# Group norm behind the scan: variance spread to every lane by the head's ones, root over all channels

## Chip, cores, metric

The kernel runs on one core of one Trainium2 chip. The metric is the device time of one execution in microseconds (us). Before the change: median 2129.03 us of three runs (2128.38 to 2130.15).

## What is computed

The reference is one layer of a hybrid encoder trunk for two request groups (1024 prompt tokens, 64 sample tokens): an RMS norm, one input projection, three mixers side by side (RWKV-7 time mixing with 8 heads of 64, sliding-window attention, cross-attention into 256 memory tokens), gated branch projections, an output projection, then a gated MLP with a causal convolution of width 3. The change touches only the end of the RWKV mixer, behind its scan:

```python
mean = jnp.mean(o, axis=-1, keepdims=True)              # over the 64 channels of a head
var = jnp.mean(jnp.square(o - mean), axis=-1, keepdims=True)
o = ((o - mean) * lax.rsqrt(var + GN_EPS)).reshape(B, T, RWKV_W) * ln_g + ln_b
bonus = jnp.sum(rh * kh * r_k, axis=-1, keepdims=True) * vh
o = (o + bonus.reshape(B, T, RWKV_W)) * g               # g = sigmoid(xg) @ g2
```

## The kernel before

Activations lie feature-major: channels on the 128 partitions, tokens along the free axis. Tokens go in three groups of 384, 384 and 320 (`GROUPS`). 512 RWKV channels are four tiles m of 128 partitions, so a tile holds two heads.

Dense work is a list of units (`dense_units`, L132). A unit is one weight tile: `kt` k-tiles, and for each three matmuls in fp32r (hi x hi, L301; lo x hi, L302; hi x lo, L303). ScalarE (ACT) rounds the raw weight to `w_hi` (L319), VectorE (DVE) subtracts to get `w_lo` (L469), and TensorE (PE) waits for `w_lo` of its unit. Both splits of unit u+2 are issued while unit u runs. The raw weights come by SP's DMA queue into a ring of four (L239). Two PSUM banks take the sums in turn: a unit may begin when the bank of the unit two before has been read, for a gate unit by ACT's tanh (L333), for a branch unit by DVE (L508), followed by the addition of L551. Gate units have eight k-tiles (two halves of 12 matmuls), branch units four (12 matmuls).

The order of the whole is written by hand (`in_order`, L2113). Every engine runs the same list of steps, and after each step issues a fixed number of dense half units. Behind the scan stand the six steps s0 to s5 of the norm (`post_pe`, `post_dve`, `post_act`, `post_sync`), with 1, 1, 2, 1, 1, 1 half units after them (`RECURRENCE_HALVES`, L2110). Instructions of one engine run in this order, so a late instruction holds up the dense work that stands behind it. On DVE the order inside a unit is: first the reads of the previous unit's bank (L508), then, behind the first half if there are two, the split of unit u+2 (L469), then L551.

The norm before, for one group:

- s0: PE sums each head (four f32 products with `ones_head`, L1969, into the four banks of `pp`); DVE centres `o` (L1999) and makes r*k*r_k in `rk` (L2001); ACT squares (L2039).
- s1: PE sums the squares of all four tiles into one bank `p_row` through the tables `to_rows2` (L1974): each head's variance comes to stand in rows, tile m in the 32 partitions `ROWS[m]`. Then four products of `rk` with `ones_head` (L1978). DVE adds the epsilon (L2005) and multiplies the sums of `rk` by v (L2008). ACT starts the root: Ln, then Exp (L98, L100), each with a table load.
- s2: DVE refines the root with three passes over 384 columns (L106, L108, L110).
- s3: PE spreads the root back to all channels with four products from 32 rows (L1984, table `from_rows2`); DVE applies it with `ln_g` (L2015), then adds `ln_b` and the bonus (L2020).
- s4: PE makes the gate g from the low-rank factor (L1988); DVE multiplies (L2026); ACT rounds to `oa_hi` (L2045).
- s5: DVE makes `oa_lo` (L2030).

`post_sync` (L1945) waits on SP's queue until the scan is done and then loads the two tables again with eight DMAs (`load_tables`, L1364), since the tables lie in memory that the scan uses. The weights that SP loads stand behind it.

Of the kernel before, what the change touches and what calls it, by code (L numbers as in the profile page):

```python
# [30 lines left out]
ALU = mybir.AluOpType  # L31
AX = mybir.AxisListType

P = 128
# [17 lines left out]
GN_EPS = 64e-5  # L52
# [34 lines left out]
def vec(c, name, i=0, n=1):  # L87
    a = VEC[name][0] + i
    return c.vecs[:, a:a + n]


ROOT = 6
# [10 lines left out]
def rsqrt_dve(dve, xs, t, y, done, n):  # L103

    dve.wait_ge(done, n + 2)
    dve.tensor_tensor(t, xs, y, ALU.mult).then_inc(done, 1)  # L106
    dve.wait_ge(done, n + 3)
    dve.scalar_tensor_tensor(t, t, -0.5, y, ALU.mult, ALU.mult).then_inc(done, 1)  # L108
    dve.wait_ge(done, n + 4)
    dve.scalar_tensor_tensor(y, t, 1.5, y, ALU.add, ALU.mult).then_inc(done, 1)  # L110
# [1250 lines left out]
ROWS = [slice(32 * m, 32 * m + 32) for m in range(4)]  # L1361


def load_tables(sp, c, to_rows, from_rows):  # L1364

    for m in range(4):
        sp.dma_start(to_rows[:, :, ROWS[m]], c.a["to_rows"][:, 0:4, ROWS[0]]).then_inc(c.S["tables"], 16)
        sp.dma_start(from_rows[ROWS[m], :], c.a["from_rows"][ROWS[0], m, :]).then_inc(c.S["tables"], 16)
# [142 lines left out]
def prep_pe(pe, c, g):  # L1511
    S, T = c.S, GROUPS[g][1]
    col = slice(0, T)

    def product(m, lhs, rhs):
        pe.matmul(c.pp[:, m, col], lhs, rhs, start=True, stop=True).then_inc(S["prod"], 1)

    pe.wait_ge(S["tan"], 10 * g + 1)
    pe.wait_ge(S["exps"], 9 * (g + 1))
    pe.wait_ge(S["pt_read"], 9 * (g + 1))  # L1520
    for n in range(8):
        rows, cols, _, _ = decay_or_rate(c, g, n)
        if n >= 4:
            pe.wait_ge(S["tan"], 10 * g + 2 + n - 4 + 1)
        product(n % 4, c.lora[rows, 0, cols], c.ar[rows, X_WA, col])
        if n == 3:
            yield
    yield
    pe.wait_ge(S["tables"], 128 * (2 * g + 1))
    pe.wait_ge(S["kk_sq"], g + 1)  # L1530
    for m in range(4):
        mm = pe.matmul(c.p_row[:, col], c.to_rows[:, m, :], c.kk_sq[:, m, col], start=(m == 0), stop=(m == 3))
    mm.then_inc(S["rows"], 1)
    yield from idle(6)
    pe.wait_ge(S["kk_y"], ROOT * (g + 1))
    pe.wait_ge(S["tan"], 10 * (g + 1))
    for m in range(4):
        product(m, c.from_rows[ROWS[m], :], c.r_y[ROWS[m], col])
    yield
    yield  # L1540
# [403 lines left out]

def post_sync(sp, c, g):  # L1945
    S = c.S
    sp.wait_ge(S["solve_read"], 3 * c.pair_of[g][1])
    sp.wait_ge(S["osum"], min(6 * (g + 1), N_CHUNKS))
    sp.wait_ge(S["state"], min(6 * (g + 1), N_CHUNKS))
    load_tables(sp, c, c.to_rows2, c.from_rows2)  # L1950
    yield from idle(3)
    if g == LAST:
        for dst, src in (("o_rp", c.state[(N_CHUNKS - 1) % 2]), ("o_rs", c.state[N_CHUNKS % 2])):
            for e in range(2):
                sp.dma_start(c.a[dst][H[e], :, H[e]], src[H[e], :, :]).then_inc(S["stored"], 16)
            yield
    else:
        yield from idle(2)
    yield from idle(POST_STEPS - 5)


def post_pe(pe, c, g):
    S, T = c.S, GROUPS[g][1]
    col, o = slice(0, T), c.ar[:, X_O, :]
    done = min(6 * (g + 1), N_CHUNKS)
    pe.wait_ge(S["o_read"], done)
    pe.wait_ge(S["state"], done)
    for m in range(4):
        pe.matmul(c.pp[:, m, col], c.ones_head[:, :], o[:, m, col], start=True, stop=True).then_inc(S["o_prod"], 1)  # L1969
    yield  # L1970
    pe.wait_ge(S["tables"], 128 * (2 * g + 2))
    for m in range(4):
        pe.wait_ge(S["centred_sq"], 4 * g + m + 1)
        mm = pe.matmul(c.p_row[:, col], c.to_rows2[:, m, :], c.o_sq[:, m, col], start=(m == 0), stop=(m == 3))  # L1974
    mm.then_inc(S["var"], 1)
    for m in range(4):
        pe.wait_ge(S["o_step"], 24 * g + 4 + m + 1)
        pe.matmul(c.pp[:, m, col], c.ones_head[:, :], c.rk[:, m, col], start=True, stop=True).then_inc(S["o_prod"], 1)  # L1978
    yield
    yield  # L1980
    pe.wait_ge(S["gn_y"], ROOT * (g + 1))
    for m in range(4):
        pe.wait_ge(S["o_step"], 24 * g + 8 + m + 1)
        pe.matmul(c.pp[:, m, col], c.from_rows2[ROWS[m], :], c.g_y[ROWS[m], col], start=True, stop=True).then_inc(S["o_prod"], 1)  # L1984
    yield
    for m in range(4):
        pe.wait_ge(S["o_step"], 24 * g + 12 + m + 1)
        pe.matmul(c.pp[:, m, col], c.lora[:, 1, m * P:(m + 1) * P], c.ar[:, X_XG, col], start=True,  # L1988
                  stop=True).then_inc(S["o_prod"], 1)
    yield  # L1990
    yield


def post_dve(dve, c, g):
    S, T = c.S, GROUPS[g][1]
    ar, col, o = c.ar, slice(0, T), c.ar[:, X_O, :]
    for m in range(4):
        dve.wait_ge(S["o_prod"], 16 * g + m + 1)
        dve.scalar_tensor_tensor(o[:, m, col], c.pp[:, m, col], -1.0 / 64, o[:, m, col], ALU.mult, ALU.add).then_inc(S["o_step"], 1)  # L1999
    for m in range(4):  # L2000
        dve.scalar_tensor_tensor(c.rk[:, m, col], ar[:, 16 + m, col], vec(c, "rk", m), ar[:, 20 + m, col], ALU.mult,  # L2001
                                 ALU.mult).then_inc(S["o_step"], 1)
    yield
    dve.wait_ge(S["var"], g + 1)
    dve.tensor_scalar(c.g_xs[:, col], c.p_row[:, col], GN_EPS, None, ALU.add).then_inc(S["gn_y"], 1)  # L2005
    for m in range(4):
        dve.wait_ge(S["o_prod"], 16 * g + 4 + m + 1)
        dve.tensor_tensor(c.rk[:, m, col], c.pp[:, m, col], ar[:, 24 + m, col], ALU.mult).then_inc(S["o_step"], 1)  # L2008
    yield
    rsqrt_dve(dve, c.g_xs[:, col], c.g_t[:, col], c.g_y[:, col], S["gn_y"], ROOT * g + 1)  # L2010
    yield
    dve.wait_ge(S["o_step"], 24 * g + 4)
    for m in range(4):
        dve.wait_ge(S["o_prod"], 16 * g + 8 + m + 1)
        dve.scalar_tensor_tensor(o[:, m, col], o[:, m, col], vec(c, "ln_g", m), c.pp[:, m, col], ALU.mult,  # L2015
                                 ALU.mult).then_inc(S["o_step"], 1)
    dve.wait_ge(S["o_step"], 24 * g + 12)
    for m in range(4):
        dve.wait_ge(S["o_step"], 24 * g + 12 + m + 1)
        dve.scalar_tensor_tensor(o[:, m, col], o[:, m, col], vec(c, "ln_b", m), c.rk[:, m, col], ALU.add,  # L2020
                                 ALU.add).then_inc(S["o_step"], 1)
    yield
    for m in range(4):
        dve.wait_ge(S["o_step"], 24 * g + 16 + m + 1)
        dve.wait_ge(S["o_prod"], 16 * g + 12 + m + 1)
        dve.tensor_tensor(o[:, m, col], c.pp[:, m, col], o[:, m, col], ALU.mult).then_inc(S["o_step"], 1)  # L2026
    yield
    for m in range(4):
        dve.wait_ge(S["oa_hi"], 4 * g + m + 1)
        dve.tensor_tensor(c.oa_lo[:, m, col], o[:, m, col], c.oa_hi[:, m, col].bitcast(F32), ALU.subtract).then_inc(S["oa_lo"], 1)  # L2030
    yield


def post_act(act, c, g):
    S, T = c.S, GROUPS[g][1]
    col, o = slice(0, T), c.ar[:, X_O, :]
    for m in range(4):
        act.wait_ge(S["o_step"], 24 * g + 0 + m + 1)
        act.activation(c.o_sq[:, m, col], o[:, m, col], ACT.Square).then_inc(S["centred_sq"], 1)  # L2039
    yield  # L2040
    rsqrt_act(act, c, c.g_xs[:, col], c.g_t[:, col], c.g_y[:, col], S["gn_y"], ROOT * g + 1)
    yield from idle(3)
    for m in range(4):
        act.wait_ge(S["o_step"], 24 * g + 20 + m + 1)
        act.activation(c.oa_hi[:, m, col], o[:, m, col], ACT.Copy).then_inc(S["oa_hi"], 1)  # L2045
    yield from idle(2)
# [122 lines left out]
N_CHUNKS = (SEQ + DEC) // CHUNK  # L2169
# [13 lines left out]
operands edge decays hats gram_b low gram_k powers powers_read turned_v turned_bk y1 y_added y_sum lkv_sum lkv_read  # L2183
mprod solve solve_read low_read b_read k_read v_in bk_read flipped m_read
xs x_read s0p_in sa_sum sa_read ssum state old_r osum o_read
centred_sq var gn_y o_prod o_step oa_hi oa_lo consts_in ones_in vecs_in set_up""".split()


def allocate(nc, c, k):
    def sb(stack, name, shape, dtype=F32):  # L2190
        return stack.enter_context(nc.sbuf_tensor(name, [P, *shape], dtype))
# [37 lines left out]
    with ExitStack() as f:  # L2229
# [17 lines left out]
            c.to_rows, c.from_rows = sb(s, "k_to_rows", [4, P]), sb(s, "k_from_rows", [P])  # L2247
        with ExitStack() as s:
            c.o_sq, c.rk = sb(s, "o_sq", [4, T]), sb(s, "rk", [4, T])
            c.g_xs, c.g_t, c.g_y = (sb(s, n, [T]) for n in ("g_xs", "g_t", "g_y"))  # L2250
            c.to_rows2, c.from_rows2 = sb(s, "to_rows2", [4, P]), sb(s, "from_rows2", [P])
        C = CHUNK
        c.a_r = [sb(f, f"a_r{b}", [4, 2, 2 * C]) for b in range(2)]
        c.pc = [sb(f, f"pc{b}", [4, 2]) for b in range(2)]
# [251 lines left out]
```

## Time and profile before

| | us |
|---|---|
| three runs | 2128.38, 2129.03, 2130.15 |
| the profiled execution, its own time | 2127.29 |
| its span in the trace | 2125.50 |
| PE busy | 2067.0 |
| DVE busy | 1269.8 |
| ACT busy | 949.4 |

The trace is one execution. Every instruction has a start in us from the span's start and a duration. "Idle before" is the time for which its engine did nothing ahead of it, with the instruction that ended it. An f32 product on PE is recorded as two instructions, so four products are x8. Durations of PE overlap, so what a product costs is read from one start to the next.

### The profile page before, as it was taken

Reading aid. Unit: us, or ns where it says so; the run is one execution under the profiler, and the core shown is the slowest. Engines: PE = TensorE matmul, PEld = TensorE weight load, DVE = VectorE, ACT = ScalarE, POOL = GpSimd, SP = SyncE. Lnnn points to the kernel's source line nnn. Section 1 sums busy time; section 2 is a strip of 40 time slices with the busy share of each in tenths; the row PEclk is TensorE's granted clock in tenths of the full one; section 3 lists DMA queues with packets and bytes.
Section 4 is the critical chain, followed back from the end, with each engine's and each line's share of the span. In section 5 each row is a group of like instructions: output and inputs, shape, how many; then the busy total and the mean of one; then the engine's idle time right before and its main releaser. Section 6 shows DMA issues by size and latency. Waiting matters only on the chain.

```text
span 2125.5 us, 41146 instructions
## 1 busy us (share of the span) xinstructions
PE 2067.0 (97%) x17305; PEld 1962.3 (92%) x17305; DVE 1269.8 (60%) x2090; ACT 949.4 (45%) x1571; POOL 158.2 (7%) x265
## 2 busy tenths in 40 slices
PE   7999999999999999999999999999999999999999
PEld 6888899899999998889989999999878898999999
DVE  6666653656666545774446676654466645667753
ACT  6466332445444435643333544443375333455442
POOL 1000011001111010001000011100100010011110
PEclk9999999999999998999999999999999999999999
DMA  6422212354435452231124444455533213545554
GB/s 189 133 77 76 76 52 57 96 161 125 124 126 158 141 173 70 70 96 47 53 73 141 135 127 123 127 161 143 155 95 87 76 47 83 163 144 151 151 150 135
DMA packets 95961, 242.65 MB, mean 114 GB/s; under 512 B 24320, under 2 KB 35712, under 8 KB 95776
## 3 DMA queue, kind: packets, MB, share of 16 engines
q1 hardware_dynamic: 93984, 235.42, 36.9%
q0 software_dynamic: 1792, 4.59, 0.9%
q8 instruction: 137, 2.24, 0.4%
q14 instruction: 48, 0.39, 0.1%
HBM read 233.88 MB, written 6.09 MB: 113 GB/s over the span
## 4 chain that ended last, share of the span: by engine, by line
PE 86%; DVE 6%; ACT 3%; issue 2%; DMA 1%; SPq 0%; DVEq 0%; ACTq 0%
PE sums L301 24%; PE sums L303 22%; PE sums L302 22%; PE px L1567 5%; DVE w_lo L469 1%; PE px L1580 1%; PE ps_o L1117 1%; PE pz L1843 1%; PE ps_t L1095 1%; PE ps_s L1081 1%; ACT w_hi L319 1%; DMA raw<-w_attn 1%; PE ps_o L1112 1%; PE ps_s L1078 1%; DVE s L1196 1%
## 5 line engine op out<-in xcount | busy, mean ns | idle before, releaser
L301 PE MATMUL sums<-x_hi,w_hi 128*128 128x384 f32 (+1 forms) x2192 | 736.5, 336 | 17.3 <-DVE q L494 5.0
L303 PE MATMUL sums<-x_hi,w_lo 128*128 128x384 f32 (+1 forms) x2192 | 719.0, 328 | 0.0
L302 PE MATMUL sums<-x_lo,w_hi 128*128 128x384 f32 (+1 forms) x2192 | 718.6, 328 | 0.0
L469 DVE TENSOR_TENSOR w_lo<-raw,w_hi 128x1024 fp32r<-128x1024 f32 (+1 forms) x452 | 527.6, 1168 | 301.6 <-ACT w_hi L319 301.0
L319 ACT ACTIVATE w_hi<-raw 128x1024 fp32r<-128x1024 f32 (+1 forms) x452 | 441.1, 976 | 494.5 <-PE sums L303 274.4
L301 PEld LDWEIGHTS sums<-x_hi,w_hi 128*128 128x128 f32 x2192 | 414.6, 189 | 42.1 <-issue 27.7
L302 PEld LDWEIGHTS sums<-x_lo,w_hi 128*128 128x128 f32 x2192 | 415.0, 189 | 1.3
L303 PEld LDWEIGHTS sums<-x_hi,w_lo 128*128 128x128 f32 x2192 | 414.7, 189 | 0.0
L301 PE MATMUL sums<-h_hi,w_hi 128*128 128x384 f32 (+1 forms) x528 | 172.5, 327 | 0.0
L302 PE MATMUL sums<-h_lo,w_hi 128*128 128x384 f32 (+1 forms) x528 | 172.0, 326 | 0.0
L303 PE MATMUL sums<-h_hi,w_lo 128*128 128x384 f32 (+1 forms) x528 | 172.0, 326 | 0.0
L301 PE MATMUL sums<-o_hi,w_hi 128*128 128x384 f32 (+2 forms) x432 | 147.0, 340 | 8.0 <-DVE merged L508 3.8
L303 PE MATMUL sums<-o_hi,w_lo 128*128 128x384 f32 (+2 forms) x432 | 141.1, 327 | 0.0
L302 PE MATMUL sums<-o_lo,w_hi 128*128 128x384 f32 (+2 forms) x432 | 141.1, 327 | 0.0
L301 PEld LDWEIGHTS sums<-h_hi,w_hi 128*128 128x128 f32 x528 | 99.1, 188 | 0.2
L302 PEld LDWEIGHTS sums<-h_lo,w_hi 128*128 128x128 f32 x528 | 99.1, 188 | 0.2
L303 PEld LDWEIGHTS sums<-h_hi,w_lo 128*128 128x128 f32 x528 | 99.1, 188 | 0.0
L301 PEld LDWEIGHTS sums<-o_hi,w_hi 128*128 128x128 f32 x432 | 81.4, 188 | 15.2 <-issue 7.9
L366 ACT ACTIVATE gl<-cv 128x384 f32<-128x384 f32 (+1 forms) x66 | 33.6, 508 | 116.5 <-DVE cv L573 116.5
L434 POOL TENSOR_TENSOR h<-h,gl 128x384 f32<-128x384 f32 (+1 forms) x88 | 67.5, 778 | 232.0 <-DVE h L531 216.4
L302 PEld LDWEIGHTS sums<-o_lo,w_hi 128*128 128x128 f32 x432 | 81.6, 189 | 0.8
L303 PEld LDWEIGHTS sums<-o_hi,w_lo 128*128 128x128 f32 x432 | 81.6, 189 | 0.0
(314 smaller groups left out, 2512.6 us busy)
## 6 DMA issues: line engine op xcount, KB each, us to landing
raw<-w_up SPq DMA_DIRECT2D x132, 512.0 KB, 3.6
raw<-w_gate SPq DMA_DIRECT2D x72, 512.0 KB, 3.6
raw<-w_down SPq DMA_DIRECT2D x48, 512.0 KB, 3.6
raw<-w_rwkv SPq DMA_DIRECT2D x42, 512.0 KB, 3.6
raw<-w_branch SPq DMA_DIRECT2D x72, 256.0 KB, 2.7
raw<-w_attn SPq DMA_DIRECT2D x30, 512.0 KB, 4.1
raw<-w_out SPq DMA_DIRECT2D x24, 512.0 KB, 3.6
raw<-w_down_end SPq DMA_DIRECT2D x24, 384.0 KB, 3.1
```

The source lines that it names most:

```text
L301: pe.matmul(out, wh[:, ws], n.hi[:, k, :], start=(n.begins and k == 0), stop=False)
L302: pe.matmul(out, wh[:, ws], n.lo[:, k, :], start=False, stop=False)
L303: mm = pe.matmul(out, wl[:, ws], n.hi[:, k, :], start=False, stop=(n.ends and k == n.kt - 1))
L319: act.activation(hi_of(c, u), raw_of(c, u), ACT.Copy).then_inc(S["w_hi"], 1)
L366: act.activation(c.gl[i % 2][:, 0:w], c.cv[i % 2][:, 0:w], ACT.Gelu_apprx_tanh).then_inc(S["gelu"], 1)
L434: ins = pool.tensor_tensor(h[:, tok], h[:, tok], c.gl[i % 2][:, col], ALU.mult)
L469: dve.tensor_tensor(lo_of(c, u), raw_of(c, u), hi_of(c, u).bitcast(F32), ALU.subtract).then_inc(S["w_lo"], 1)
L1078: mm = pe.matmul(c.ps_s[0:p.nq, e, jj * 256 + cols.start:jj * 256 + cols.stop], c.q[H[e], 2 * p.r + jj, tok], c.kw[H[e], at + cols.start:a ...
L1081: mm = pe.matmul(c.ps_s[0:p.nq, e, jj * 256:jj * 256 + 256], c.q[:, 4 + 2 * e + jj, tok], c.mk[:, int(p.sample), 2 * e + jj, :], start=Tru ...
L1095: mm = pe.transpose(out, src, c.ident[:, :])
L1112: mm = pe.matmul(out_of(c, p)[H[e], :, :], c.vt[0:nk, first + n, H[e]], c.pt[0:nk, e, :, n, 0:p.nq], start=opens, stop=ends, skip_group_ch ...
L1567: mm = eng.matmul(out[H[u], h * CHUNK:(h + 1) * CHUNK], tok(lhs, u, h), tok(rhs, u, h), start=True, stop=True)
```

## The change

The squares are multiplied with `ones_head` too, tile by tile, into the four banks of `pp`: each channel's lane then holds the variance sum of its own head. DVE reads each bank into `g_xs`, which, like `g_t` and `g_y`, now has four tiles (1536 columns for a group of 384). The root (Ln, Exp, three DVE passes) runs over all of these. The result is already in every channel's lane, so L1984 is gone, and so are both tables and their loads. As `pp` is used for the variance and then for the sums of `rk`, the products of `rk` wait until DVE has read each bank (`var_read`, and `gn_y` for the last). These products move from s1 to s2, with DVE's product with v, which now stands in s2 ahead of the root's three passes.

```diff
@@ prep_pe
-    pe.wait_ge(S["tables"], 128 * (2 * g + 1))
+    pe.wait_ge(S["tables"], 128 * (g + 1))
@@ post_sync
-    sp.wait_ge(S["solve_read"], 3 * c.pair_of[g][1])
-    sp.wait_ge(S["osum"], min(6 * (g + 1), N_CHUNKS))
-    sp.wait_ge(S["state"], min(6 * (g + 1), N_CHUNKS))
-    load_tables(sp, c, c.to_rows2, c.from_rows2)
     yield from idle(3)
     if g == LAST:
+        sp.wait_ge(S["state"], N_CHUNKS)
@@ post_pe
     yield
-    pe.wait_ge(S["tables"], 128 * (2 * g + 2))
     for m in range(4):
         pe.wait_ge(S["centred_sq"], 4 * g + m + 1)
-        mm = pe.matmul(c.p_row[:, col], c.to_rows2[:, m, :], c.o_sq[:, m, col], start=(m == 0), stop=(m == 3))
-    mm.then_inc(S["var"], 1)
+        pe.matmul(c.pp[:, m, col], c.ones_head[:, :], c.o_sq[:, m, col], start=True, stop=True).then_inc(S["var"], 1)
+    yield
     for m in range(4):
         pe.wait_ge(S["o_step"], 24 * g + 4 + m + 1)
+        if m < 3:
+            pe.wait_ge(S["var_read"], 3 * g + m + 1)
+        else:
+            pe.wait_ge(S["gn_y"], ROOT * g + 1)
         pe.matmul(c.pp[:, m, col], c.ones_head[:, :], c.rk[:, m, col], start=True, stop=True).then_inc(S["o_prod"], 1)
     yield
     yield
-    pe.wait_ge(S["gn_y"], ROOT * (g + 1))
     for m in range(4):
         pe.wait_ge(S["o_step"], 24 * g + 8 + m + 1)
-        pe.matmul(c.pp[:, m, col], c.from_rows2[ROWS[m], :], c.g_y[ROWS[m], col], start=True, stop=True).then_inc(S["o_prod"], 1)
-    yield
-    for m in range(4):
-        pe.wait_ge(S["o_step"], 24 * g + 12 + m + 1)
         pe.matmul(c.pp[:, m, col], c.lora[:, 1, m * P:(m + 1) * P], c.ar[:, X_XG, col], start=True,
...
@@ post_dve
     yield
-    dve.wait_ge(S["var"], g + 1)
-    dve.tensor_scalar(c.g_xs[:, col], c.p_row[:, col], GN_EPS, None, ALU.add).then_inc(S["gn_y"], 1)
     for m in range(4):
-        dve.wait_ge(S["o_prod"], 16 * g + 4 + m + 1)
+        dve.wait_ge(S["var"], 4 * g + m + 1)
+        dve.tensor_scalar(c.g_xs[:, m, col], c.pp[:, m, col], 1.0 / 64, GN_EPS, ALU.mult,
+                          ALU.add).then_inc(S["var_read" if m < 3 else "gn_y"], 1)
+    yield
+    for m in range(4):
+        dve.wait_ge(S["o_prod"], 12 * g + 4 + m + 1)
         dve.tensor_tensor(c.rk[:, m, col], c.pp[:, m, col], ar[:, 24 + m, col], ALU.mult).then_inc(S["o_step"], 1)
-    yield
-    rsqrt_dve(dve, c.g_xs[:, col], c.g_t[:, col], c.g_y[:, col], S["gn_y"], ROOT * g + 1)
+    rsqrt_dve(dve, c.g_xs[:, :, col], c.g_t[:, :, col], c.g_y[:, :, col], S["gn_y"], ROOT * g + 1)
     yield
     dve.wait_ge(S["o_step"], 24 * g + 4)
+    dve.wait_ge(S["gn_y"], ROOT * (g + 1))
     for m in range(4):
-        dve.wait_ge(S["o_prod"], 16 * g + 8 + m + 1)
-        dve.scalar_tensor_tensor(o[:, m, col], o[:, m, col], vec(c, "ln_g", m), c.pp[:, m, col], ALU.mult,
+        dve.scalar_tensor_tensor(o[:, m, col], o[:, m, col], vec(c, "ln_g", m), c.g_y[:, m, col], ALU.mult,
...
@@ post_act
-    rsqrt_act(act, c, c.g_xs[:, col], c.g_t[:, col], c.g_y[:, col], S["gn_y"], ROOT * g + 1)
+    rsqrt_act(act, c, c.g_xs[:, :, col], c.g_t[:, :, col], c.g_y[:, :, col], S["gn_y"], ROOT * g + 1)
@@ allocate
-            c.g_xs, c.g_t, c.g_y = (sb(s, n, [T]) for n in ("g_xs", "g_t", "g_y"))
-            c.to_rows2, c.from_rows2 = sb(s, "to_rows2", [4, P]), sb(s, "from_rows2", [P])
+            c.g_xs, c.g_t, c.g_y = (sb(s, n, [4, T]) for n in ("g_xs", "g_t", "g_y"))
```

## Rows read from the trace of the kernel before

**Rows 1.** The page's busy shares (TensorE), and the chain that ended last, by engine.
```profile
PE 2067.0 (97%) x17305; PEld 1962.3 (92%) x17305; DVE 1269.8 (60%) x2090; ACT 949.4 (45%) x1571; POOL 158.2 (7%) x265
...
PE 86%; DVE 6%; ACT 3%; issue 2%; DMA 1%; SPq 0%; DVEq 0%; ACTq 0%
```

**Rows 2.** Timeline of PE, first group: start us, us, instruction.
```profile
383.29 2.74 PE L1974 MATMUL p_row<-o_sq,to_rows 128*128 128x384 f32 x8
385.87 2.74 PE L1978 MATMUL pp<-rk,k_ones_head 128*128 128x384 f32 x8
...
392.61 0.34 PE L301 MATMUL sums<-o_hi,w_hi 128*128 128x384 f32 x1
...
394.55 0.34 PE L303 MATMUL sums<-o_hi,w_lo 128*128 128x384 f32 x1
394.82 0.93 PE L1984 MATMUL pp<-g_y,from_rows 32*128 32x384 f32 x8
...
395.96 0.34 PE L302 MATMUL sums<-x_lo,w_hi 128*128 128x384 f32 x1
...
404.65 0.34 PE L301 MATMUL sums<-x_hi,w_hi 128*128 128x384 f32 x1
```

**Rows 3.** Timeline of DVE in the same stretch.
```profile
386.07 0.56 DVE L2005 TENSOR_SCALAR g_xs<-p_row 128x384 f32<-128x384 f32 x1 [1.42 <-PE p_row L1974]
386.71 2.49 DVE L2008 TENSOR_TENSOR rk<-pp,ar 128x384 f32<-128x384 f32 x4
389.12 0.54 DVE L508 SCALAR_TENSOR_TENSOR th<-th,sums 128x384 f32<-128x384 f32 x1
...
391.24 1.22 DVE L469 TENSOR_TENSOR w_lo<-raw,w_hi 128x1024 fp32r<-128x1024 f32 x1
392.37 0.55 DVE L551 TENSOR_TENSOR merged<-merged,th 128x384 f32<-128x384 f32 x1
393.53 0.69 DVE L469 TENSOR_TENSOR w_lo<-raw,w_hi 128x512 fp32r<-128x512 f32 x1 [0.61 <-ACT w_hi L319]
395.84 2.19 DVE L2015 SCALAR_TENSOR_TENSOR ar<-ar,k_vecs,pp 128x384 f32<-128x384 f32 x4 [1.62 <-PE pp L1984]
...
402.39 1.21 DVE L469 TENSOR_TENSOR w_lo<-raw,w_hi 128x1024 fp32r<-128x1024 f32 x1
```

**Rows 4.** Timeline of ACT in the same stretch.
```profile
386.66 0.52 ACT L98 ACTIVATE g_t<-g_xs 128x384 f32<-128x384 f32 x1 [1.97 <-DVE g_xs L2005]
387.20 1.28 ACT L100 ACT_TABLE_LOAD   x1
...
403.46 0.47 ACT L333 ACTIVATE th<-sums 128x384 f32<-128x384 f32 x1
```

**Rows 5.** Passes 1536 columns wide, by line and by tile: ns min/median/max.
```profile
L1480 DVE TENSOR_TENSOR ar<-ar,t x3: 1492/1758/1758, 227.9 to 1653.2; 128x1536 f32<-128x1536 f32 x2, 128x1280 f32<-128x1280 f32 x1
...
L1503 ACT ACTIVATE kk_sq<-ar x3: 1275/1492/1492, 204.6 to 1632.2; 128x1536 f32<-128x1536 f32 x2, 128x1280 f32<-128x1280 f32 x1
```

**Rows 6.** Waits of SP's queue (total, times, longest); PE ahead of L1974.
```profile
SPq L1949 <- PE pz L1865: 11.0, 2, 5.5
...
  DMA from_rows<-from_rows: 0.4, 1
```

**Rows 7.** PE waits over 2 us past 40 us, and stretches behind them (clock).
```profile
831.91 1.10 PE L1095 MATMUL ps_t<-k_ident,p 128*128 128x128 f32 x8 [2.38 <-ACT p L1296]
1544.66 1.09 PE L1095 MATMUL ps_t<-k_ident,p 128*128 128x128 f32 x8 [3.05 <-ACT p L1296]
1655.24 0.39 PE L301 MATMUL sums<-o_hi,w_hi 128*128 128x320 f32 x1 [2.22 <-DVE merged L508]
...
832.00:836.00 4.00, 4.00 (x19) 4.00 (x20) 2.88 (x6) 3.76 (x11) 0.00 (x0) 0.64 0.00 0
1545.00:1549.00 4.00, 4.00 (x31) 4.00 (x29) 3.09 (x7) 3.76 (x12) 0.00 (x0) 1.00 0.19 27
1655.70:1659.10 3.40, 3.12 (x19) 2.71 (x21) 3.12 (x7) 1.07 (x3) 0.00 (x0) 0.50 0.07 27
```

More of the change, by code:

```diff
@@ L1997, in post_dve @@
     for m in range(4):
-        dve.wait_ge(S["o_prod"], 16 * g + m + 1)
+        dve.wait_ge(S["o_prod"], 12 * g + m + 1)
         dve.scalar_tensor_tensor(o[:, m, col], c.pp[:, m, col], -1.0 / 64, o[:, m, col], ALU.mult, ALU.add).then_inc(S["o_step"], 1)
@@ L2024, in post_dve @@
         dve.wait_ge(S["o_step"], 24 * g + 16 + m + 1)
-        dve.wait_ge(S["o_prod"], 16 * g + 12 + m + 1)
+        dve.wait_ge(S["o_prod"], 12 * g + 8 + m + 1)
         dve.tensor_tensor(o[:, m, col], c.pp[:, m, col], o[:, m, col], ALU.mult).then_inc(S["o_step"], 1)
@@ L2185 @@
 xs x_read s0p_in sa_sum sa_read ssum state old_r osum o_read
-centred_sq var gn_y o_prod o_step oa_hi oa_lo consts_in ones_in vecs_in set_up""".split()
+centred_sq var var_read gn_y o_prod o_step oa_hi oa_lo consts_in ones_in vecs_in set_up""".split()
 def allocate(nc, c, k):
```

## Prediction

> **What bounds the kernel now.** I began with the page's busy shares and the chain that ended last: TensorE (PE) is busy for 97% of the span and holds 86% of the chain [rows 1]. So the kernel is a row of dense matmuls with other work woven in. An edit pays only by what it takes from PE's own line, or costs by a wait that it puts into that line. I then read the instructions in order of time around the norm of the first group of 384 tokens, PE first [rows 2], then VectorE (DVE) [rows 3] and ScalarE (ACT) [rows 4]. PE has no idle there: in [rows 2] no line carries an "idle before" bracket. The stretch repeats itself for the second group and, with 320 columns, for the third.
>
> I name the weight units after the scan, in PE's order: A (branch), B (gate), C (branch), D (gate), E (branch), F (gate). A gate unit is two halves of 12 matmuls, a branch unit is 12. Around them stand the six steps of the norm, s0 to s5, and each engine issues a step, then the dense work counted for it. On DVE the split that makes w_lo of unit u+2 comes while u runs, so w_lo of D stands behind s2, and w_lo of F behind s4.
>
> **PE's own work.** The sum of a head costs four f32 products: 385.87 - 383.29 = 2.58 us [rows 2]. Before, the squares go through four such products (to_rows2), after, through four with ones_head: the same count, shape and price, so nothing changes. What disappears is the four spreading products from 32 rows. L303 at 394.55 and L302 at 395.96 lie 1.41 us apart, and between them, beside those products, are two steps of the dense pace. C's 11 steps take 394.55 - 392.61 = 1.94, or 0.176 each, so the spreading costs 1.41 - 0.35 = **1.06 us** a group. With three groups that is 3.2 us gained at most. The table loads go too: eight DMAs a group on SP's queue, behind a wait that totals 11.0 us there; but PE waited for the tables only 0.4 us in all, in one group [rows 6]. I take the loads as hidden otherwise, since [rows 2] shows no wait for a weight. If that cover were gone (weights late), removing them would be a gain, bounded by the same 0.4.
>
> **DVE and ACT.** The root now covers 1536 columns in place of 384. One f32 pass of that width takes 1.758 us on DVE and 1.492 us on ACT [rows 5] (1.492 and 1.275 at the 1280 columns of the third group). The two passes with a scalar have no row of that width. The lower bound is the 0.95 that half a two-input pass would give by those 1.758, the upper the 2.2 of four separate 384-wide passes (2.19 in [rows 3]); I take 1.77, since what differs is the scalar and not the two tensors streamed.
>
> Now the schedule, on the first group's clock. A ends at 383.29, as now. The variance products run 383.29 to 385.87, and B's first half (12 x 0.174 = 2.08) to 387.95. The products of rk run 387.95 to 390.53, B's second half to 392.61, C to 394.72. So up to the end of C nothing has moved, only the order: a half unit now stands between variance and rk, which moves the rk products 2.08 later. Their new wait for var_read costs nothing: DVE's four reads of the variance (0.56 each, L2005) end at 386.07 + 0.56 = 386.63, because the fourth product lands when the single sum landed before. That is 1.3 before PE asks, and behind that wait PE has only its own next half unit. SP's new wait for the last state, ahead of the two final stores, comes three steps after the scan has ended: nothing.
>
> ACT: Ln starts at 386.66 as before (it waits for that fourth read) and takes 1.49 instead of 0.52; the table load takes 1.28 [rows 4]; Exp ends at 386.66 + 1.49 + 0.02 + 1.28 + 1.49 = 390.94. Behind it on ACT stands w_hi of D, still done before 392.5.
>
> DVE: rk times v starts 0.84 after PE's first rk product (386.71 - 385.87), at 388.79, and keeps its 2.41 (386.71 to 389.12), so DVE is free at 391.20; Exp is then done. The three dependent passes of the root, with 0.04 between them, take 1.80 + 1.81 + 1.77 - 0.08 of overlap = 5.30, so w_lo of D starts at **396.5** in place of 391.24 and is there at 397.7. PE wanted D at 394.72. So PE stands still for some **3.1 us** ahead of D. D's second matmul comes at 398.0 against 395.96: the group is 2.0 late net of the spreading that is gone.
>
> This is where the cover ran out. The work ahead of w_lo of D was hidden with 395.96 - (391.24 + 1.22) = 3.5 us to spare; the change moves it by 5.3 us and takes 1.06 us of PE's work away.
>
> What is late next is F. After w_lo of D, DVE does L551 (+1.13), w_lo of E (+0.47, by overlap) and starts the ln_g passes 0.60 later, at 398.7. From there the chain is as before: in [rows 3] ln_g at 395.84 leads to w_lo of F at 402.39, 6.55 later, so 405.3, ready at 406.5. ACT's tanh that frees the bank for F ran 403.46 to 403.93, 7.62 to 8.09 after the ln_g, so now to 406.8. PE without a wait would end E at 404.65 + 2.0 = 406.7. F therefore starts at 406.85 to 406.9 against 404.65 [rows 2, 4]: **+2.25 us**. F lasts 4.2 and DVE then catches up. The later dense units are bound by PE, so nothing gives this back. In the third group both the root (1.49 + 1.50 + 1.50) and the matmuls that cover it are shorter by a sixth, so I take 2.3 there, the 0.4 of the tables inside it.
>
> Sum of the schedule: 2 x 2.25 + 2.3 = **+6.8 us**.
>
> **The clock.** A wait of PE can cost more than itself. Behind the 2.38 us that PE waited before 831.91, the granted clock was 0.64 over four us; the 2.22 us at 1655.24 were followed by 0.50; the 3.05 us at 1544.66 were followed by 1.00 [rows 7]. So a new wait of 3.1 us may be followed by a spell at 1.2 GHz, some 3.4 us long by the window of 1655.7. Half the work of such a spell is lost, 1.7 us, of which the second wait (at F) takes back 0.15 to 0.6: 1.5 net. Bounds are 0 and 3 x 1.7 = 5.1. Two of three such waits fell, so I take two of three: **+3.0 us**.
>
> [...]
>
> Forecast: 6.8 + 3.0 = +9.8 us. The profiled execution took 2127.29 us around a span of 2125.50, and would become 2137.1; the median of the three runs is 2129.03, 1.7 above it, and the same difference on it gives **2138.8 us**.
>
> **Rivals.** (a) The clock spares all three waits: +6.8, 2135.8 us. (b) It falls at all three: +11.3, 2140.3 us. The forecast with (a), (b) and one fall lie on one line, a wait ahead of D. (c) The other side: DVE's wide root stays hidden, and only the removal is seen. Its place is w_lo of D; it decides if the three passes take under 5.30 - 3.1 = 2.2 us together (0.7 each). The price would then be 3 x -1.06 - 0.4 = -3.6: 2125.4 us. For it: another pass on DVE may be faster than a column a cycle; against it: the 1.758 of a two-tensor pass at that very width, and the root's passes all read two tensors. Even this is only 0.17%. (d) The passes with a scalar are dearer or DVE and ACT disturb each other: 2.2 us each instead of 1.77 adds 0.9 a group, +12.5, 2141.5. (e) The edit does less than it says, if the lost waits of SP were the real limit; no PE line names a load, so this is nearly nothing.
>
> **Chances.** About 0.2% (4.3 us) is what a measurement of this kernel can tell from no change. Wait with one or two falls of the clock (2137 to 2139) 0.45; (a) 0.20; (b) 0.14; (d) 0.07; (c) 0.05; a partly hidden root between (c) and (a), 0.09. Slower by over 0.2% (above 2133.3): 0.87; within: 0.11; faster: 0.02. The range leaves out (c) and most of the partly hidden cases below, and the end of (d) above: 2133.5 to 2142.0.
>
> **What would show it.** In the profile after: L106, L108 and L110 at 1.76 us each at 1536 columns; L1984 gone from PE, with L1978 a half unit behind L1974; L98 still starting 0.6 us after the first DVE read of a full sum, and Exp 3 us longer ahead of w_hi; PE idle of about 3 us before L301 of D, released by DVE w_lo L469, three times, in place of none; then a small one before F, released by ACT th L333; a granted clock of 0.5 behind one to three of these. The forecast is wrong if PE's waits for w_lo L469 stay near the one short one of now, or if a wait at the rk products (var_read) appears instead.

## The result, and the profile after

The changed kernel took 2136.05 us (median of four runs, 2133.99 to 2139.97) beside 2128.70 for the kernel before: ratio 1.0041, 95% interval 1.0029 to 1.0053, or 6 to 11 us slower (7.4 by the medians). The forecast was 2138.8 (2133.5 to 2142.0), 9.8 slower. The profiled execution took 2133.99 us, with a span of 2132.2.

First the page's busy shares and its clock line, which answer to [rows 1].

```profile
PE 2066.2 (97%) x17281; PEld 1963.3 (92%) x17281; DVE 1284.6 (60%) x2099; ACT 955.2 (45%) x1571; POOL 158.2 (7%) x265
...
PEclk9999999999999999999999999999999999999999
```

PE has 24 records fewer, and 0.8 us less busy time, and yet the span is 6.7 us longer. VectorE gained 14.8 us, ScalarE 5.8. At slices of 53 us the page shows neither the waits nor the clock.

The waits of PE, in us: total, times, longest.

```profile
PE sums L301 <- DVE w_lo L469: 8.5, 3, 2.9
PE ps_t L1095 <- ACT p L1296: 7.2, 4, 3.2
```

The first line is new: three waits for w_lo, one a group. Before, this releaser stood at one wait of 0.8 us, at the start of the program. Now the first group by time. PE:

```profile
388.23 2.74 PE L1978 MATMUL pp<-rk,k_ones_head 128*128 128x384 f32 x8
...
398.01 0.44 PE L301 MATMUL sums<-x_hi,w_hi 128*128 128x384 f32 x1 [2.83 <-DVE w_lo L469]
400.20 2.74 PE L1983 MATMUL pp<-ar,k_lora 128*128 128x384 f32 x8
...
407.19 0.41 PE L301 MATMUL sums<-x_hi,w_hi 128*128 128x384 f32 x1
407.44 0.34 PE L302 MATMUL sums<-x_lo,w_hi 128*128 128x384 f32 x1
```

DVE, where w_lo of D (396.74) stands behind three passes of 1.76 us:

```profile
389.07 2.49 DVE L2006 TENSOR_TENSOR rk<-pp,ar 128x384 f32<-128x384 f32 x4 [1.73 <-PE pp L1978]
391.48 1.75 DVE L106 TENSOR_TENSOR g_t<-g_xs,g_y 128x1536 f32<-128x1536 f32 x1
393.26 1.76 DVE L108 SCALAR_TENSOR_TENSOR g_t<-g_t,g_y 128x1536 f32<-128x1536 f32 x1
395.06 1.76 DVE L110 SCALAR_TENSOR_TENSOR g_y<-g_t,g_y 128x1536 f32<-128x1536 f32 x1
396.74 1.22 DVE L469 TENSOR_TENSOR w_lo<-raw,w_hi 128x1024 fp32r<-128x1024 f32 x1
...
405.51 1.20 DVE L469 TENSOR_TENSOR w_lo<-raw,w_hi 128x1024 fp32r<-128x1024 f32 x1
```

ACT, where the two passes of the root are 1.49 us long and w_hi of D stands behind them:

```profile
386.91 1.49 ACT L98 ACTIVATE g_t<-g_xs 128x1536 f32<-128x1536 f32 x1 [1.98 <-DVE g_xs L2001]
388.42 1.28 ACT L100 ACT_TABLE_LOAD   x1
389.71 1.49 ACT L100 ACTIVATE g_y<-g_t 128x1536 f32<-128x1536 f32 x1
391.10 1.05 ACT L319 ACTIVATE w_hi<-raw 128x1024 fp32r<-128x1024 f32 x1
...
406.57 0.47 ACT L333 ACTIVATE th<-sums 128x384 f32<-128x384 f32 x1
```

This execution is 0.25 us later than the one before when the first group's norm begins, so 0.25 is to be taken off each time when it is held against [rows 2 to 4]; a time shifted so is said below to be "on the old clock". F's first matmul, recorded at 407.19, is then at 406.94, 2.29 later than the 404.65 of [rows 2]. Its second, recorded at 407.44, is at 407.19, 2.36 later than before (404.83, a step of 0.18 behind the 404.65).

To compare kernels without the chance of the rest, I use one length: from the first product of s0 (here at 378.84) to F's second matmul (407.44): 28.60 us. The same length in the kernel before is 26.24 in the first two groups and 22.45 in the third. Of the 22.45, nearly 0.4 is the wait for the tables in front of L1974 [rows 6]; an execution with the same order of steps but without that wait took 22.07 (the one with only ScalarE widened, below). After, it is 28.60, 28.60 and 25.72. The third is the one behind whose wait the clock fell: the next rows are stretches behind the three waits, with the granted clock as the third number from the end (0.52 in the third; near 0.5 means 1.2 GHz, 1.00 means 2.4 GHz).

```profile
398.20:401.60 3.40, 3.40 (x17) 2.87 (x17) 3.40 (x8) 0.00 (x0) 0.00 (x0) 1.00 0.02 5
1118.00:1121.40 3.40, 3.40 (x17) 2.87 (x17) 3.40 (x8) 0.00 (x0) 0.00 (x0) 1.00 0.00 0
1809.20:1812.60 3.40, 3.15 (x12) 3.15 (x13) 3.40 (x8) 0.47 (x1) 0.00 (x0) 0.52 0.25 66
```

The three lengths together are 8.0 us longer than in the profile before, and the span is only 6.7 us longer. Between the norms of the first two groups, where nothing was changed, the changed kernel came out 1.9 us shorter, and 0.6 longer elsewhere. One stretch of that part, first in the kernel before, then in the changed one:

```profile
812.70:822.80 10.10, 10.10 (x43) 9.81 (x42) 1.55 (x9) 2.70 (x4) 0.00 (x0) 0.50 0.01 2
```

```profile
812.70:822.80 10.10, 10.10 (x60) 10.10 (x60) 0.91 (x4) 3.04 (x5) 0.00 (x0) 0.67 0.18 54
```

Here the kernel before stood at the lower clock throughout and the changed one for two thirds of the time, so the changed one lost some 1.7 us less (an estimate: half of the 3.4 us of half clock that it was spared). Such falls, with no long wait of PE ahead of them, differ from execution to execution (the profile of the changed kernel whose first group took 31.16 us, below, has 10.2 us there again), and every comparison of two times below has them in it.

### The profile page after: what moved, and what is told of

Its sections match the earlier page's. It is cut to its first block, busy times and chain, and to the rows that moved or that the text cites. A ratio compares the mean times of both kernels' runs of the same rounds, so it can differ in the third digit from the quotient of the medians.

```text
span 2132.2 us, 41086 instructions
## 1 busy us (share of the span) xinstructions
PE 2066.2 (97%) x17281; PEld 1963.3 (92%) x17281; DVE 1284.6 (60%) x2099; ACT 955.2 (45%) x1571; POOL 158.2 (7%) x265
## 4 chain that ended last, share of the span: by engine, by line
PE 85%; DVE 7%; ACT 3%; issue 2%; DMA 1%; SPq 0%; DVEq 0%; ACTq 0%
PE sums L301 24%; PE sums L302 22%; PE sums L303 22%; PE px L1567 5%; DVE w_lo L469 1%; PE ps_t L1095 1%; PE px L1580 1%; PE ps_o L1117 1%; PE pz L1843 1%; PE ps_s L1081 1%; PE ps_o L1112 1%; DMA raw<-w_attn 1%; DVE s L1196 1%; ACT w_hi L319 1%; PE ps_s L1078 1%
## 5 line engine op out<-in xcount | busy, mean ns | idle before, releaser
L469 DVE TENSOR_TENSOR w_lo<-raw,w_hi 128x1024 fp32r<-128x1024 f32 (+1 forms) x452 | 528.0, 1169 | 298.8 <-ACT w_hi L319 298.2
```

The costliest lines, as they stand in the source:

```text
L469: dve.tensor_tensor(lo_of(c, u), raw_of(c, u), hi_of(c, u).bitcast(F32), ALU.subtract).then_inc(S["w_lo"], 1)
```

## The experiments

Theory W: VectorE's three wide passes stand ahead of w_lo of D, PE waits there, and behind some of the waits the clock falls. The rivals are named with each run. A "fall" is a stretch at the lower clock; the "lengths" are those from s0 to F, group by group. The first four ran on one chip, with 16 runs of the kernel before (2126.57 us).

### The changed kernel again

No edit.

> The changed kernel unchanged, for its spread. Theory W (three waits of PE ahead of D, of 2.8 us each, worth about 2.3 us a group net of the spreading, plus half-clock spells of 1.7 us behind some of them): median 2134 to 2139 us, and the runs spread over more than 3 us, with the mean granted clock falling from about 0.990 to 0.987 as the time rises. Rival V (the spread is chance of the chip and has nothing to do with the waits): a spread like that of the kernel before, 3 us or less, and no order between clock and time.

Measured: 2136.61 us (2135.35 to 2139.51), ratio 1.0051 (1.0038 to 1.0064). The runs lie at a mean clock of 0.989 or 0.987: 2135.35 and 2136.61 at 0.989, 2136.16, 2139.01 and 2139.51 at 0.987. The order is there, though not strict. Neither that nor the spread of 4.2 us decides between W and V, since the 16 runs of the kernel before on this chip spread just as far (2124.76 to 2129.01), and its two slowest have low mean clocks too (0.989 and 0.988). What speaks for W is the profile, which has two falls behind the waits:

```profile
1115.78 0.69 PE L301 MATMUL sums<-x_hi,w_hi 128*128 128x384 f32 x1 [2.83 <-DVE w_lo L469]
...
395.90:399.30 3.40, 2.93 (x15) 2.66 (x16) 3.40 (x7) 0.24 (x1) 0.00 (x0) 1.00 0.02 5
1115.50:1122.30 6.80, 6.52 (x17) 5.48 (x18) 6.47 (x13) 0.38 (x2) 0.00 (x0) 0.53 0.00 0
1811.70:1815.10 3.40, 3.23 (x13) 3.23 (x14) 3.40 (x9) 0.50 (x1) 0.00 (x0) 0.54 0.24 66
```

The lengths are 28.59, 31.21 and 25.54. The second group's wait is the same 2.83 us as in the profile above, where the group took 28.60. Here the clock stood near half for 6.8 us behind it, and the group is 2.6 longer.

### Without the refining passes

```diff
-    rsqrt_dve(dve, c.g_xs[:, :, col], c.g_t[:, :, col], c.g_y[:, :, col], S["gn_y"], ROOT * g + 1)
```

with `gn_y` counted in threes. This kernel leaves out the refinement of this root; it stays Exp of Ln.

> Leaves out the three refining passes of this root on VectorE (the root stays ScalarE's Ln and Exp). Theory W: w_lo of D starts 5.3 us earlier, when its w_hi is there (about 392.2), so PE has no wait ahead of D and takes only the gain of the spreading products: 1.06 us a group less than before, about 3.5 us below the kernel before, 2125 us (9 to 13 below the changed one). Rival R (the reorder, ScalarE's wide Ln and Exp or the wait for var_read cost the time): still 5 us or more above the kernel before, with PE waiting ahead of D or at L1978.

Measured: 2125.07 us (2121.89 to 2131.09), ratio 0.9994 (0.9985 to 1.0003); 11.5 us below the changed kernel on the same chip. The lengths are 25.24, 25.24 and 21.39: 1.00, 1.00 and 1.06 less than before. The wait line for L469 is gone from PE. VectorE's timeline:

```profile
389.28 2.49 DVE L2006 TENSOR_TENSOR rk<-pp,ar 128x384 f32<-128x384 f32 x4 [1.73 <-PE pp L1978]
392.40 1.23 DVE L469 TENSOR_TENSOR w_lo<-raw,w_hi 128x1024 fp32r<-128x1024 f32 x1 [0.62 <-ACT w_hi L319]
```

w_lo now waits for w_hi, which still stands behind the wide Ln and Exp, and is in time all the same. So without the three passes the new order of the products, the wait for var_read and ScalarE's wide passes cost PE nothing: rival R falls. What they add to the delay when the passes are there, this run does not show; it is worked out at the end. The lengths sum to a gain of 3.1 us (2.7 if the third group is held against 22.07), and the runs to 1.5, with an interval (3.2 faster to 0.6 slower) that holds both, so the 3.1 is shown in the profile and not in the time.

### The wide passes later

```diff
-    rsqrt_dve(dve, c.g_xs[:, :, col], c.g_t[:, :, col], c.g_y[:, :, col], S["gn_y"], ROOT * g + 1)
     yield
+    rsqrt_dve(dve, c.g_xs[:, :, col], c.g_t[:, :, col], c.g_y[:, :, col], S["gn_y"], ROOT * g + 1)
```

> The same work, with the three wide passes moved from s2 to s3, behind the splits of D and E on VectorE. Theory W1 (it is only the place in the queue that costs): PE's wait ahead of D goes and the time falls to that of the kernel before or below, 2125 to 2129 us. Theory W2 (VectorE has no room at all for 5.3 us between the sums of rk and the split of F, wherever they stand): the wait ahead of D goes, but w_lo of F comes near 408 in the first group in place of 406.7, and PE waits some 4 us ahead of F: 3 us a group above the kernel before, 2137 to 2142 us.

Measured: 2138.45 us (2135.70 to 2140.61), ratio 1.0055 (1.0042 to 1.0068). The first group took 29.54 us, 3.3 above before. The wait ahead of D is gone, and came back two units later:

```profile
400.49 2.20 DVE L2017 SCALAR_TENSOR_TENSOR ar<-ar,k_vecs,rk 128x384 f32<-128x384 f32 x4
402.61 0.55 DVE L508 SCALAR_TENSOR_TENSOR merged<-th,sums 128x384 f32<-128x384 f32 x1
```

```profile
403.30 0.41 PE L301 MATMUL sums<-o_hi,w_hi 128*128 128x384 f32 x1 [2.86 <-DVE merged L508]
406.62 0.41 PE L301 MATMUL sums<-x_hi,w_hi 128*128 128x384 f32 x1 [0.96 <-ACT th L333]
```

W2 held, and its place was wrong. I had put all 4 us ahead of F; 2.86 came ahead of E, which waits for the bank that L508 frees, and L508 stands behind the same passes. Both sum to 3.8. The other two groups took 30.26 and 26.34 us, with waits of 2.86 and 3.55 us ahead of E, and the clock fell behind both. So moving the passes back does not help: the first group, with no fall, is 0.9 us longer than in the changed kernel. At both places PE ends up waiting for VectorE, which has no room for the passes between the sums of rk and F.

### The wait filled

```diff
     yield
+    for m in range(4):
+        pe.matmul(c.p_row[:, col], c.ones_head[:, :], c.o_sq[:, m, col], start=(m == 0), stop=(m == 3))
     yield
```

in step s3 of the changed kernel's `post_pe`; nobody reads the sum.

> The changed kernel with four f32 products (2.58 us) that nobody reads, put on PE at s3, where it waits 2.8 us ahead of D. Theory W with the clock: D starts when it did (bound by w_lo), no half-clock spell follows, so the profile's sums of waits fall by 7 us with no loss, and the median lies at the undisturbed 2134 us or 1 to 3 us below the changed kernel's median, with a smaller spread. Rival: PE's own work is what counts, and 3 x 2.58 = 7.7 us are added.

Measured: 2133.07 us (2132.25 to 2133.92, six runs), ratio 1.0030 (1.0019 to 1.0042). PE does 7.3 us more work (2.58 in each of the first two groups, 2.15 in the third), and the kernel is 3.5 us faster than without it, a little more than the 1 to 3 expected: the slowest of these six runs is below the fastest of the five of the changed kernel. The lengths are 28.60, 28.60 and 24.91, and the spread is 1.7 us in place of 4.2.

```profile
395.33 2.74 PE L1981 MATMUL p_row<-o_sq,k_ones_head 128*128 128x384 f32 x8
398.33 0.44 PE L301 MATMUL sums<-x_hi,w_hi 128*128 128x384 f32 x1 [0.26 <-DVE w_lo L469]
...
395.00:402.00 7.00, 6.75 (x28) 4.80 (x27) 6.97 (x11) 1.06 (x1) 0.00 (x0) 1.00 0.30 95
1115.00:1122.00 7.00, 6.75 (x28) 4.68 (x27) 7.00 (x13) 1.06 (x1) 0.00 (x0) 1.00 0.13 37
1808.00:1815.00 7.00, 6.59 (x38) 5.96 (x39) 7.00 (x17) 1.58 (x4) 0.00 (x0) 1.00 0.16 43
```

D starts when w_lo is there, as before, and the clock is 1.00 behind all three places. So this splits the loss in two. The schedule alone: 2133.07 - 2126.57 = 6.5 us by the runs, 2.36 + 2.36 + 2.46 = 7.2 by the lengths (7.6 if the third group is held against 22.07). The rest, 3.5 us, goes with the falls behind the three waits, as far as falls elsewhere were alike in both sets of runs.

### Only VectorE's passes widened, in the kernel before

```diff
-    rsqrt_dve(dve, c.g_xs[:, col], c.g_t[:, col], c.g_y[:, col], S["gn_y"], ROOT * g + 1)
+    four = lambda t: t.rearrange("p (a t) -> p a t", a=1).to_broadcast([P, 4, T])
+    xs, y, t, z, n = four(c.g_xs[:, col]), four(c.g_y[:, col]), c.g_t4[:, :, col], c.g_z[:, :, col], ROOT * g + 1
...
```

followed by the same three instructions on these, and L1984 reading `g_z`. This run and the next share another chip, with 19 runs of the kernel before (2127.34 us).

> The kernel before, with only VectorE's three refining passes widened to 4 x 384 columns by repeating their inputs; results as before. Theory W: w_lo of D starts 3.6 us later than before (about 394.9 on its clock), which eats the 3.5 us to spare; the spreading products still wait only for the root, so PE waits under 0.5 us ahead of D and some 0.6 ahead of F: 0.5 to 1 us a group, +1.5 to +3 us on the kernel before. Rival R (the wide passes are hidden): 0.

Measured: 2132.22 us (2128.11 to 2133.14), ratio 1.0021 (1.0012 to 1.0031). The lengths are 26.94, 26.93 and 23.30, so +0.70, +0.69 and +0.85: 2.2 us together. The third had no wait for the tables; against 22.07 it is +1.23, and the sum 2.6. Both sums are inside what was expected. Its VectorE, in an execution that is 0.73 us early, so that w_lo of D is at 394.84 on the old clock, 3.60 later than before (expected 394.9):

```profile
392.44 1.76 DVE L2017 SCALAR_TENSOR_TENSOR g_z<-g_t,g_y 128x1536 f32<-128x1536 f32 x1
394.11 1.22 DVE L469 TENSOR_TENSOR w_lo<-raw,w_hi 128x1024 fp32r<-128x1024 f32 x1
...
402.86 1.22 DVE L469 TENSOR_TENSOR w_lo<-raw,w_hi 128x1024 fp32r<-128x1024 f32 x1
```

R (hidden) falls. The runs show 4.5 us (2.6 to 6.6), above the expected range; the 2.6 of the lengths is at the lower end of the interval. Where the rest lies stays open: no fall of the clock stands in these stretches of the one profile, and falls elsewhere were not counted over the runs.

### Only ScalarE's passes widened, in the kernel before

```diff
-    rsqrt_act(act, c, c.g_xs[:, col], c.g_t[:, col], c.g_y[:, col], S["gn_y"], ROOT * g + 1)
+    four = c.g_xs[:, col].rearrange("p (a t) -> p a t", a=1).to_broadcast([P, 4, T])
+    rsqrt_act(act, c, four, c.g_t4[:, :, col], c.g_y4[:, :, col], S["gn_y"], ROOT * g + 1)
```

with VectorE and L1984 on the first quarter of `g_y4`.

> The kernel before, with only ScalarE's Ln and Exp widened to 4 x 384 columns (1.49 us in place of 0.52 each); results as before. Theory W: the root is 1.9 us later, w_lo of D starts near 393 and is there 1.6 us before PE asks: no change, within 1 us. Rival S (ScalarE's wide passes are what delays D): 2 us a group, +6 us.

Measured: 2127.76 us, ratio 1.0003 (0.9994 to 1.0013), lengths 26.24, 26.24 and 22.07. No change. w_lo of D starts at 393.16:

```profile
391.50 0.56 DVE L106 TENSOR_TENSOR g_t<-g_xs,g_y 128x384 f32<-128x384 f32 x1 [1.31 <-ACT g_y L100]
...
393.16 1.22 DVE L469 TENSOR_TENSOR w_lo<-raw,w_hi 128x1024 fp32r<-128x1024 f32 x1
```

It is there at 394.4, and D's second matmul comes at 396.48 in this execution, which is 0.53 us late. On the old clock w_lo of D starts at 392.63, 1.39 later than before, well inside the 3.5 us to spare; that is why it costs nothing. Rival S, by which these passes alone would cost 6 us, falls. The 1.31 us for which VectorE sat idle are that delay: its refining passes waited for Exp.

### Four single executions

The changed kernel twice, the filled one and the one without refinement once, to count the falls. All ran on a third chip, where the one run of the kernel before took 2127.47 us.

> The changed kernel once more, one look, to count the falls of the clock behind its three waits. Theory W: one to three of the waits are followed by a stretch at half clock, and a group whose wait is followed by one takes 0.8 to 2.6 us longer from the first product of s0 to F than the 28.60 (25 in the third) without. Rival V: the groups take the same with and without.

Measured: 2138.16 us; lengths 31.16, 28.59 and 25.66, with falls behind the first and the third wait. The first:

```profile
397.72 0.69 PE L301 MATMUL sums<-x_hi,w_hi 128*128 128x384 f32 x1 [2.83 <-DVE w_lo L469]
...
396.40:403.20 6.80, 5.48 (x15) 4.87 (x16) 6.80 (x13) 0.89 (x1) 0.00 (x0) 0.54 0.08 31
```

> As the look before it: one to three falls, and a longer group where there is one.

Measured: 2134.53 us; 28.60, 28.60 and 25.71, a fall behind the third wait only.

> The kernel with the filled wait once more. Theory W: no fall behind any of the three places, 28.60 us in the first two groups. Rival V: falls as often as in the changed kernel.

Measured: 2136.37 us, which is outside the 2132 to 2134 of the six runs; but 28.60, 28.60 and 24.90, with no fall at the three places. The mean clock of this execution is 0.988 against 0.991 in the other profile, so it had more falls elsewhere. One of them, with the same program part in the first profile of this kernel behind it:

```profile
1614.40:1621.20 6.80, 6.80 (x30) 5.48 (x28) 3.27 (x7) 4.69 (x14) 0.00 (x0) 0.50 0.26 77
```

```profile
1600.00:1624.00 24.00, 23.79 (x165) 20.53 (x165) 14.55 (x30) 13.34 (x36) 0.00 (x0) 1.00 0.21 64
```

> Leaves out the refining passes, as before. 25.2, 25.2 and 21.4 us from s0 to F again; with no wait there, no fall there. The time of a run then differs from another only by falls elsewhere, at the small products of attention and behind the waits that the kernel before has as well.

Measured: 2123.64 us; 25.24, 25.24 and 21.40, no fall there.

Over the four profiles of the changed kernel, 6 of the 12 waits were followed by a fall: the third group's each time, for 0.6 to 0.8 us over the 24.91 of the filled kernel, and 2 of the 8 in the first two groups, for 2.6 us each. That is (0.8 + 3.2 + 3.3 + 0.8) / 4 = 2.0 us an execution. In the two profiles of the filled kernel none of the six places was followed by a fall. Rival V falls: the same group takes 28.60 or 31.2 by whether the clock fell. For the time of a whole execution, falls elsewhere count as much: on this chip the filled kernel took 2136.37, between the 2134.53 and 2138.16 of the changed one.

## Why the prediction was right, point by point

**PE's own work.** Right. Four variance products at the old price, the spreading gone for 1.06 us: measured 1.00 in the first two groups of the kernel without refinement.

**Nothing moves up to the end of C.** Right. L1978 at 388.23 is 387.98 on the old clock (forecast 387.95), with no wait for var_read, and Ln starts 0.25 later, which is the shift of the whole execution.

**The root's passes.** Right. 1.75, 1.76 and 1.76 us against 1.76, 1.77 and 1.77. The bounds of 0.95 and 2.2 for the passes with a scalar were wider than needed; like the pass without one they run at the price of two streamed tensors, and ScalarE's two at the 1.49 of the Square.

**w_lo of D and the wait.** Right. Forecast start 396.5, measured 396.49 on the old clock. The wait stood in the text as 3.1, though its own numbers (397.7 - 394.72) give 3.0. Measured, from where D would have begun (a step behind C's last matmul, 395.01) to 398.01 it is 3.0; the record's 2.83 begins at the end of C's last matmul, 0.16 later. D's second matmul was to be 2.0 late and is 2.1 late (398.29 - 0.25 against 395.96). F's first matmul came 2.29 late, forecast 2.25, as the tanh for F ends at 407.04 - 0.25 = 406.79 (forecast 406.8) and F starts 0.15 us behind that. Its second, which the lengths go by, came 2.36 late.

**The third group.** Slightly too small, 2.3 for 2.46. The 2.3 held the 0.4 of the tables as a gain, so without it 2.7 stood against the 2.84 measured from 22.07. I had scaled by the columns, and its wait is the longest (2.88). Sum of the schedule: 6.8 forecast, 7.2 by the lengths, 6.5 by the runs with the wait filled.

**The clock.** Right in kind, by luck in size. I took two falls, each 3.4 us long and worth 1.5 net. Measured are 1.5 falls an execution, of two kinds: in the third group 3.4 us long and worth 0.7, since the wait at F takes about half of it back (against the filled kernel, the products of the gate g behind D's first half come 1.5 us later and F's second matmul 0.8); in the first two groups 6.8 us long and worth 2.6. The sum, 2.0 by four profiles and 3.5 by the medians with and without filling, stands around the 3.0 of the text. The total of +9.8 stands beside +7.4 in the first measurement and +10.0 in the second; that it came so near the latter is luck too. The Trainium skill (TensorE: Matmul & The Clock Gate, "HAM oscillation — how this bites in real kernels") tells of a kernel in which a wait of some 3 to 5 us at every tile lowers the clock every time. The waits here are shorter, 2.83 to 2.88 us, and half of them were followed by a fall.

**The rivals.** (c), the passes hidden, is refuted by the wait line itself and by the kernel before with only VectorE widened. (d) is refuted by the durations. (a) and (b) are cases of single executions: falls of one and of two were seen, and none of the four had none or three. (e): SP's loads were no limit, and the gain of dropping them is at most the 0.4 of [rows 6]. That wait stands in the profile of the kernel before and in neither of its two variants with widened passes.

**Where the time went**, then: w_lo of D starts 5.25 us later than before (396.49 for 391.24), against 3.5 us to spare. Of this, 3.60 is the added length of the three passes on VectorE, the same as in the kernel before with only these widened. The other 1.65 is that they start later, at 391.23 on the old clock in place of 389.58. Two things hold them back, and each would do it nearly alone: the product with v, which comes 2.1 us later in the new order and leaves VectorE free at 391.48 (recorded), and the wide Exp, which ends at 391.20 (recorded). In the kernel before, the wide Ln and Exp alone moved w_lo of D by 1.39. Neither the 3.60 by itself (0.70 us a group) nor the other two without the passes (nothing) cost much; together they do. No run has the wide passes of both engines in the old order of the products, so what the order by itself adds is not shown. The four reads of the variance cost nothing: VectorE stands idle for 1.73 us behind them. From 389.07 on it works without a pause while PE needs three things from it: w_lo of D, the bank that L508 reads, and w_lo of F. All this gave +7, of which the removal of the spreading is already taken off, and the clock added 2 to 3.5.

## What to carry to other kernels

Dropping small matmuls that bring a compact result back to all lanes also multiplies the vector work on it, here by four. Before doing so, look for the next thing that the dominant engine needs and that stands behind that work in the same queue, and count the slack to it: here 3.5 us against 5.3. Count all delays on the way to it together, since each of them alone can be nearly free. If a wait can't be avoided, it can cost more than its length (here 2.6 us more where the clock fell behind a wait of 2.83), and that varies from run to run; a variant that fills it with work that nobody reads tells the two parts apart.

Of the versions that spread the variance early, the one without refinement is the only one that is not slower than the kernel before: 1.5 us faster, within its uncertainty, and it leaves out work on the root that the others do. No run showed a version with the refinement that beats the kernel before.

## What I had not expected

A wait of the same length, 2.83 us, was followed by 6.8 us near half clock in two executions and by full clock in six cases, in the same place of the same program. Before, the three long waits that I had read were followed by 3.4 us or nothing. And some 2.6 us of f32 products that nobody reads, put into each of the three waits, made the kernel 3.5 us faster over the runs of one chip, though not in the single execution on another.
